# The S5 input product of a hybrid decoder layer, with rows of one 16-channel group by eight steps and 64 states as a column tile

## What was changed

The product now has one group in a matmul instead of a pair: its rows are the 16 channels of one group by all eight positions (128 rows), and its output is the 64 states of this group, a column tile of half the array's width. The two groups of a pair are two column tiles and write the lower and the upper 64 partitions of PSUM. The zeros between the groups of a pair are gone.

- b, bb and bp have 16 channels instead of 32, so DVE's products in `params` and `powers` are half as wide, and b is 256 KB instead of 512 KB.
- `turn_b` has 8 transposes instead of 16, into banks 6 and 7; it waits for `bt_copied` of the ct before instead of `v_copied`. `bt_copy` is one copy of 1024 columns instead of two, and now waits until the product before has been formed, as bt is still one buffer.
- `state_in` has, for each of the 8 combinations of a pair and a part, two matmuls of 65 columns in two column tiles g (64 columns of weights each) in place of the two accumulating ones with 128 columns of weights. So it is 16 matmuls before and after. It waits for `v_copied` of the ct before.
- `unstack` has 8 transfers per ct instead of 4, each into 16 partitions, with pieces of 64 columns (256 bytes).

```diff
-        bb = early.at("bb", [P, 2, PAIRS, 32])
+        bb = early.at("bb", [P, 2, PAIRS, 16])
-        bp = early.at("bp", [P, 2, 4, CH, 32])
-        bt = [early.at(f"bt{n}", [P, 4, 2, P]) for n in range(2)]
-        ust = [early.at(f"ust{n}", [P, 4, 2 * OWN + 1]) for n in range(4)]
+        bp = early.at("bp", [P, 2, 4, CH, 16])
+        bt = early.at("bt", [P, 2, 4, P])
+        ust = [early.at(f"ust{n}", [P, 8, T]) for n in range(4)]
...
-                for a in range(4):
-                    c0, n = P * (3 - a), P + (a == 0)
-                    sp.dma_start(ust[ct][32 * a:32 * a + 32, :, 0:n],
-                                 io["scratch"][ct].rearrange("(q r) c -> r q c", r=32)[:, :, c0:c0 + n]
+                for a in range(CH):
+                    s = CH - 1 - a
+                    c0, n = P * (s % 4) + OWN * (s // 4), OWN + (a == 0)
+                    sp.dma_start(ust[ct][16 * a:16 * a + 16, :, 0:n],
+                                 io["scratch"][ct].rearrange("(g r) c -> r g c", r=16)[:, :, c0:c0 + n]
                                  ).then_inc(sem(f"stacked{ct}"), 16)
...
                 if ct:
-                    pe.wait_ge(sem("v_copied"), ct)
+                    pe.wait_ge(sem("bt_copied"), ct)
...
                 for n in range(2):
                     for q in range(4):
-                        for half in range(2):
-                            c = 2 * q + half
-                            ins = tr(ps[:, 4 + 2 * n + c // 4, P * (c % 4):P * (c % 4) + P],
-                                     bp[:, n, q, 4 * half:4 * half + 4, :].rearrange("p k c -> p (k c)"))
+                        ins = tr(ps[:, 6 + n, P * q:P * q + P], bp[:, n, q, :, :].rearrange("p k c -> p (k c)"))
...
-                pe.wait_ge(sem(f"stacked{ct}"), 16 * 4)
+                pe.wait_ge(sem(f"stacked{ct}"), 16 * CH)
+                if ct:
+                    pe.wait_ge(sem("v_copied"), ct)
                 for q in range(4):
                     for n in range(2):
                         c = 2 * T * (q % 2) + T * n
-                        mm(ps[:, 4 + q // 2, c:c + T], bt[n][:, q, 0, :], ust[ct][:, q, OWN:], start=True, stop=False,
-                           skip_group_check=True)
-                        ins = mm(ps[:, 4 + q // 2, c:c + OWN], bt[n][:, q, 1, :], ust[ct][:, q, 0:OWN], start=False, stop=True,
-                                 skip_group_check=True)
-                ins.then_inc(sem("v_formed"), 1)
+                        for g in range(2):
+                            r = slice(E * g, E * g + E)
+                            ins = mm(ps[r, 4 + q // 2, c:c + T], bt[:, n, q, r], ust[ct][:, 2 * q + g, :], start=True, stop=True)
+                            if q == 3 and n == 1:
+                                ins.then_inc(sem(f"v_formed{g}"), 1)
...
-                for n in range(2):
-                    ins = A(bt[n][:, :, :, :].rearrange("p (b q) h s -> p b (q h s)", b=2), ps[:, 4 + 2 * n:6 + 2 * n, :], ACT.Copy)
-                ins.then_inc(sem("bt_copied"), 1)
+                if ct:
+                    for g in range(2):
+                        act.wait_ge(sem(f"v_formed{g}"), ct)
+                A(bt[:, :, :, :].rearrange("p n q s -> p n (q s)"), ps[:, 6:8, :], ACT.Copy).then_inc(sem("bt_copied"), 1)
...
-                    c = 32 * k
+                    c = 16 * k
```

More of the change, by code:

```diff
@@ L416, in _ @@
             for ct in range(4):
-                ins = nc.gpsimd.memset(ust[ct][:, :, 2 * OWN:], 0.0)
+                ins = nc.gpsimd.memset(ust[ct][:, :, OWN:], 0.0)
             ins.then_inc(sem("stack_zeros"), 1)
@@ L835, in bt_copy @@
                 act.wait_ge(sem("bt_turned"), ct + 1)
-                for n in range(2):
-                    ins = A(bt[n][:, :, :, :].rearrange("p (b q) h s -> p b (q h s)", b=2), ps[:, 4 + 2 * n:6 + 2 * n, :], ACT.Copy)
-                ins.then_inc(sem("bt_copied"), 1)
+                if ct:
+                    for g in range(2):
+                        act.wait_ge(sem(f"v_formed{g}"), ct)
+                A(bt[:, :, :, :].rearrange("p n q s -> p n (q s)"), ps[:, 6:8, :], ACT.Copy).then_inc(sem("bt_copied"), 1)
             def v_copy(ct):
-                act.wait_ge(sem("v_formed"), ct + 1)
+                for g in range(2):
+                    act.wait_ge(sem(f"v_formed{g}"), ct + 1)
                 if ct:
@@ L1059, in params @@
                     unit_square()
-                cf = [v(n).unsqueeze(1).unsqueeze(3).broadcast_to([P, 2, PAIRS, 32]) for n in (CFR, CFI)]
+                cf = [v(n).unsqueeze(1).unsqueeze(3).broadcast_to([P, 2, PAIRS, 16]) for n in (CFR, CFI)]
                 dve.wait_ge(sem("b_in"), 16)
-                w1, w2 = (x[:, :].rearrange("p (n a h) -> p n a h", n=2, a=PAIRS) for x in (t1, t2))
+                w1, w2 = (x[:, 0:512].rearrange("p (n a h) -> p n a h", n=2, a=PAIRS) for x in (t1, t2))
                 cmul(bb[:, 0], bb[:, 1], bb[:, :, :, :], cf[0], cf[1], False, w1, w2, lambda x, n: x[:, n])
@@ L1364, in build_program @@
 def build_program(nc):
-    shapes = {"stream": [N_CHUNKS, P, CHUNK * P], "x": [P, KD, COLS], "vec": [P, N_VEC], "b": [P, 2, PAIRS, 32],
+    shapes = {"stream": [N_CHUNKS, P, CHUNK * P], "x": [P, KD, COLS], "vec": [P, N_VEC], "b": [P, 2, PAIRS, 16],
               "c": [P, 2, PAIRS, 32], "ident": [P, P], "spool": [PBUF, MIX], "sel": [PBUF, 4, T],
@@ L1402, in core_inputs @@
     out["vec"] = np.concatenate([cols[n] for n in VEC], axis=1)
-    b, c = np.zeros((2, E, 2, PAIRS, 2, 16), np.float32), np.zeros((2, E, 2, PAIRS, 2, 16), np.float32)
+    b, c = np.zeros((2, E, 2, PAIRS, 16), np.float32), np.zeros((2, E, 2, PAIRS, 2, 16), np.float32)
     for n, (bn, cn) in enumerate((("ssm_b_re", "ssm_c_re"), ("ssm_b_im", "ssm_c_im"))):
         for g in range(2):
-            b[g, :, n, :, g, :] = a[bn][0].reshape(PAIRS, 2, E, 16)[:, g].transpose(1, 0, 2)
+            b[g, :, n, :, :] = a[bn][0].reshape(PAIRS, 2, E, 16)[:, g].transpose(1, 0, 2)
             c[g, :, n, :, g, :] = a[cn][0].reshape(PAIRS, 2, 16, E)[:, g].transpose(2, 0, 1)
-    out["b"], out["c"] = b.reshape(P, 2, PAIRS, 32), c.reshape(P, 2, PAIRS, 32)
+    out["b"], out["c"] = b.reshape(P, 2, PAIRS, 16), c.reshape(P, 2, PAIRS, 32)
     out["spool"] = a["state_pool"][0, core]
```

## The program it belongs to

```python
step = exp(log_step)[:, None]
lam_bar = exp(lam * step)                      # 32 groups x 64 complex states
b_bar = ((lam_bar - 1.0) / lam)[..., None] * bmat   # 64 states x 16 channels per group
bu = einsum('gph,blgh->blgp', b_bar, u.reshape(B, L, 32, 16))
h  = associative_scan(h_t = lam_bar * h_(t-1) + bu_t)
y  = real(einsum('ghp,blgp->blgh', cmat, h)) + D * u
```

## Baseline

| | |
|---|---|
| median of 3 runs | 327.53 us (325.95 to 341.39) |
| the profiled execution | 325.93 us |
| its span (first to last instruction of the slowest core, core 3) | 324.0 us |
| span of the other cores | 313.7 to 321.5 us |
| PE busy | 303.8 us, 94% of the span |
| PEld busy | 205.7 us, 63% |
| DVE busy | 130.0 us, 40% |
| ACT busy | 42.1 us, 13% |
| moved by DMA | 80.49 MB, 248 GB/s in the mean |

### Its profile

One profiled execution on the slowest core, in us unless ns is written; L12 is line 12 of the kernel. 1 busy time (PEld: TensorE's weight loads), 2 busy tenths in 40 slices (PEclk: granted clock), 3 DMA queues, 4 the chain that ended last, 5 costly groups with the idle time before them and its releaser, 6 DMA issues.

```text
span 324.0 us, 6762 instructions; the slowest of 8 cores (313.7 to 324.0 us)
## 1 busy us (share of the span) xinstructions
PE 303.8 (94%) x2944; PEld 205.7 (63%) x2944; DVE 130.0 (40%) x378; ACT 42.1 (13%) x94; POOL 8.2 (3%) x30
## 2 busy tenths in 40 slices
PE   3789999999999999999989999989999999999990
PEld 3668888899999995633568933544443434565540
DVE  1787989999999300570130014214011100110005
ACT  1000001303120103222220000201101110100020
POOL 0000000000000150000000000000000000000000
PEclk9699999999999999999995589997999999999996
DMA  6899986457553859888999769895999999999300
GB/s 158 255 313 339 213 193 168 98 169 269 160 231 140 285 161 238 290 266 266 293 340 344 288 235 283 278 309 195 273 311 332 356 341 343 349 342 342 135 2 33
DMA packets 16472, 80.49 MB, mean 248 GB/s; under 512 B 2022, under 2 KB 5021, under 8 KB 7868
## 3 DMA queue, kind: packets, MB, share of 16 engines
q1 hardware_dynamic: 14488, 76.56, 73.0%
q10 hardware_dynamic: 1684, 2.94, 3.7%
q0 software_dynamic: 272, 0.57, 0.6%
HBM read 78.18 MB, written 1.88 MB: 247 GB/s over the span
## 4 chain that ended last, share of the span: by engine, by line
PE 66%; DVE 25%; DMA 6%; issue 2%; ACT 1%; DVEq 0%; ACTq 0%
PE ps L533 28%; PE ps L537 15%; PE ps L493 10%; DVE t L964 4%; DVE t L965 4%; DMA bb<-b 4%; PE ps L458 3%; DMA vec<-vec 2%; PE ps L716 2%; DVE bp L966 1%; DVE par L1003 1%; PE ps L629 1%; PE ps L631 1%; DVE bp L967 1%; PE ps L720 1%
## 5 line engine op out<-in xcount | busy, mean ns | idle before, releaser
L493 PE MATMUL ps<-x_all,ring 128*128 128x65 f32 (+4 forms) x544 | 92.5, 330 | 7.1 <-DMA x_all<-x 6.1
L493 PEld LDWEIGHTS ps<-x_all,ring 128*128 128x128 f32 x544 | 82.4, 193 | 15.7 <-issue 6.4
L533 PE MATMUL ps<-ring,x_t 128*32 128x512 f32 (+1 forms) x384 | 47.1, 558 | 0.1
L537 PE MATMUL ps<-ring,x_t 128*32 128x256 f32 x384 | 29.9, 379 | 0.0
L537 PEld LDWEIGHTS ps<-ring,x_t 128*32 128x32 f32 x384 | 13.3, 110 | 24.4 <-issue 23.1
L533 PE MATMUL ps<-ring,f_t 128*32 128x512 f32 x176 | 28.1, 593 | 0.4 <-ACT f_t L922 0.4
L533 PE MATMUL ps<-ring,x_all 128*32 128x512 f32 x192 | 25.8, 595 | 0.0
L1252 DVE SCALAR_TENSOR_TENSOR fa<-ft,ps 128x384 f32<-128x384 f32 (+1 forms) x6 | 3.2, 532 | 55.6 <-ACT ft L908 55.6
L537 PE MATMUL ps<-ring,f_t 128*32 128x256 f32 x176 | 21.6, 379 | 0.0
L1210 DVE BATCH_NORM_STATS2 stat<-ps 128x6 f32<-128x512 f32 x2 | 1.4, 700 | 42.5 <-PE ps L537 42.5
L533 PEld LDWEIGHTS ps<-ring,x_t 128*32 128x32 f32 x384 | 12.8, 110 | 7.7 <-issue 1.1
(11 more groups left out here) (232 smaller groups left out, 329.5 us busy)
## 6 DMA issues: line engine op xcount, KB each, us to landing
ring<-stream SPq DMA_DIRECT2D x67, 1024.0 KB, 10.6
x_all<-x SPq DMA_DIRECT2D x4, 513.0 KB, 10.7
scratch<-u_ssm SPq DMA_DIRECT2D x4, 256.5 KB, 7.5
ring<-stream SPq DMA_DIRECT2D x2, 512.0 KB, 10.7
ust<-scratch SPq DMA_DIRECT2D x12, 64.0 KB, 2.9
bias<-bias ACTq DMA_DIRECT2D x1, 704.0 KB
bb<-b ACTq DMA_DIRECT2D x1, 512.0 KB, 11.9
cw<-c ACTq DMA_DIRECT2D x1, 512.0 KB, 15.4
```

The lines of the kernel that those rows point to most:

```text
L493: ins = mm(out, w, col, start=k == 0, stop=k == blocks - 1, skip_group_check=name == "POOL")
L533: mm(bank(name)[QUAD * q:QUAD * q + QUAD, 0:half], src[:, k, QUAD * g:QUAD * g + QUAD], w[:, half * h:half * h + half], start=first, stop= ...
L537: ins = mm(bank(name, 1)[QUAD * q:QUAD * q + QUAD, 0:dec], src[:, k, T - QUAD:T], w[:, at_:at_ + dec], start=first, stop=last, skip_group_ ...
```

## Measured

Run time went down by 4.3%.

| | before | changed |
|---|---|---|
| median | 327.53 us (325.95 to 342.02, 5 runs) | 314.63 us (310.25 to 328.51, 5 runs) |
| ratio, 95% interval | | 0.9565 [0.9517, 0.9614] |
| the profiled execution | 325.93 us | 310.25 us |
| first panel of U to the first gate (GA), median of the 8 cores | 112.9 us | 101.0 us |
| GA to the attention scores | 9.0 us | 6.4 us |

The prediction had 313.0 us and a range of 309 to 317.5. The ratio is 14.2 us of 326.5, that is 312.3 us; its interval is 12.6 to 15.8 us. The last two rows are differences of the starts of instructions in the trace of each core; they hold all the S5 input work and together are 14.5 us shorter: 11.9 before GA, 2.6 after it. From the scores to the end the cores take 183.1 to 191.6 us before and 188.0 to 191.7 us after (medians 190.6 and 190.4), so the later stages moved as a whole.

The account below looks back on a forecast made before the run. PE's instruction order was taken as the bound; transposes 3.5, product 9.5 and wait 0.5 us sum to 13.5, giving 312.4 us for the profiled execution and a median of 313.0, range 309 to 317.5 us.

Parts of the forecast that it names:

- Transposes: PE's transposes in `turn_b`: eight fewer per ct at 0.109 us each, 0.88 us per ct, 3.5 us in all.
- the sum: All gains together: 3.5 + 9.5 + 0.5 = 13.5 us, from 325.93 to 312.4 us for the profiled execution.
- The product: `state_in` on PE: 32 instructions at 0.029 us, 2.59 us less per ct, 9.5 us in all after division changes.
- going in and out of the division: Changing PE's array division around each product: 0.3 us, except in GA, where tiles of 32 precede it already.
- no overlap: Rival on the product: the two tiles do not overlap, pace 0.058 us, 9.7 us gained, median 317; chance 0.10.
- load and matmul in turn: Rival on the product: load added to matmul, 0.113 us per instruction, no gain on the product, 323.1 us; chance 0.03.
- The wait: PE's one wait for DVE's powers, at `turn_b(2)`: it goes, 0.5 us.
- DVE: Half-width products: 1.6 us less for bb, 2.7 us per `powers`; hidden by PE except in the one wait.
- The SP queue: 16 more `unstack` issues at 0.429 us make weight chunk 8 6.9 us later; 3.2 us margin before Q, cost zero.
- Packets: Rival on `unstack`: 256-byte packets take twice the engine time, 3.6 us beyond chunk 8's margin, median 316.6; chance 0.12.
- The clock: Rival: the clock falls in the S5 stage; half such a fall gives back 5 us, 317.5 us; chance 0.04.
- The end of the chain: After `state_in(3)`: vsb, scan(3) and scores are the same work from the product's end on, so they shift whole.

Follow-up runs that it names:

- experiment 4: The changed kernel with every transposition of `turn_b` issued twice, 16 per `turn_b` as before; median 314.71 us, ratio to before 0.9632.
- Experiment 1: The changed kernel with each product's matmuls reordered, all eight of one column tile, then all eight of the other; median 314.69 us, ratio to before 0.9632.
- experiment 3: The changed kernel with the last complex product of each `powers` done twice on DVE; median 335.18 us, ratio to before 1.026.
- experiment 5: The changed kernel with each `unstack` transfer cut in two, 64 instead of 32; 358.09 us on a second chip, where the kernel before took 367.21.
- experiment 10: The changed kernel with each `powers`' last product doubled, plus four 512-column f32 matmuls on PE ahead of the wait for powers(2); 338.96 us, third chip.
- experiment 6: The changed kernel with KV2, Q and GLU matmuls also split into two column tiles; 330.51 us beside 347.85 for the changed kernel, second chip.
- experiments 6 and 9: The second is experiment 6 with weight chunks 8 and 9 issued ahead of unstack(3); 350.86 us on a third chip, where the kernel before took 353.35.

## Afterwards

### Why the prediction was right, and where its terms were off

- **Transposes.** 0.88 us per ct in the sum, 0.87 measured, and experiment 4 gives the same back. Right.
- **The product.** The sum had 32 x 0.029 + 0.3 = 1.23 us per ct, measured is 1.09: the pace is 0.030, and going in and out of the division costs 1.09 - 31 x 0.030 = 0.16 us instead of 0.3. The gain is 4 x 2.43 = 9.7 us instead of 9.5. The pace came from four tiles of 32 and one tile of 64, neither the form in question; that half of one and twice the other met at the measured pace was an inference that held, not a reading. Experiment 1 shows the end without overlap at 0.054, and the rivals of no overlap and of load and matmul in turn are out.
- **The wait.** It is gone on every core. The sum had the 0.5 us of core 3 alone, where the eight cores had 0.5 to 1.3, 1.1 in the median: the wait of one core was taken for that of all. 3.5 + 9.7 + 1.1 is 14.3 us; the stages say 14.5 and the ratio 14.2. The sum's 13.5 lies inside the interval of the ratio, so it is the stages, not the whole time, that show this term. (The prediction also read PE as busy without a hole from 60 to 300 us. On core 3 it waited 3.9 us there, in five waits of which this is one; the four others, up to 1.6 us each, are not part of the change, and the changed kernel has waits of the same sizes.)
- **DVE.** 13.1 us less work against 12.4 in the sum (1.6 + 4 x 2.7), and powers(2) ready at 76.15 on core 2. That it is hidden is right. What it is worth was read too low: to cost it at the one wait holds only because it is halved with PE's work. With most of its saving in `powers` taken back the kernel is 23 us slower (experiment 3), 4 us of it by the wait and the rest by the clock.
- **The SP queue.** That it hides was right; the term was only half right. Chunk 8 was to be issued 6.9 us later. It is by 7.3 us on core 2 (68.82 to 76.13), but by nothing on core 3 (72.16 to 72.17), and from 0 to 10.4 us over the cores, 4.8 in the mean. The sum added up issues as if the queue did nothing else, but between them it waits for u on its way to the scratch tensor, and on core 3 the first unstack came 8.9 us earlier than before (36.50 instead of 45.40). How much of the 0 to 10.4 is this and how much the difference between two executions is not shown. One issue is 0.431 us in the median as put, but up to 0.787, and the eight of unstack(3) took 3.97 us on core 2 instead of 3.4. The cover was put at 3.2 us and is 3.8 at the least, 4.5 on core 2. It is the thin one all the same: 32 more issues bring a wait of 10.49 us (experiment 5).
- **Packets.** 0.028 us each, where that rival needed twice 0.036. It is out.
- **The clock.** It kept 1.00 through the S5 stage, so the forecast held. But this rival was mispriced: half of core 1's advantage, 5 us, was put on a fall. Where it did fall for long (experiments 3 and 5), it cost 11 to 21 us. The rival should have been tied to an idle PE ahead of panels of 65 columns; from such a wait the change is 1.8 us of DVE's cover and 3.8 us of the queue's away on the cores with the least.
- **The end of the chain.** The scan and the scores shift whole; the wait for them is 0.39 us. GA to scores shortens by 2.6 us, all of it the product, which took 3.72 us there before, between matmuls in other divisions of the array, and takes 1.08.

### What to carry to other kernels

An f32 matmul with few moving columns (65 here) and 128 columns of weights is bound by loading its weights: two column tiles of 64 in turn halve the load and overlap, 0.110 us per 128 columns against 2 x 0.030. Make the engines that feed it faster by the same share in the same change; here half the transposes, half of DVE's widths and no zeros go together, and the split alone was worth 2.4 of 14 us. And price a short wait of PE not by its length alone but by the clock after it: ahead of load-bound panels, waits of 3.5 to 3.8 us cost 18 to 21 us through the clock on four of eight cores.

### What the runs showed of the hardware that was not expected

- After an idle PE the granted clock can stay at 0.50 for about 40 us although PE is busy throughout, in panels of 65 columns (experiment 3, four of eight cores), and for some 25 us after a longer wait (experiment 5, core 0). Four matmuls of 512 columns in place of the idleness kept it at 1.00 on all cores (experiment 10).
- Two column tiles with the same 128 rows overlap, weight loads included: 0.030 us per instruction in turn and 0.054 in the same tile.
- A transfer of half the size takes the SP queue as long to issue: in the median 0.426 us at 16 KB (experiment 5), 0.431 at 32 KB (the changed kernel), 0.429 at 64 KB.
- In experiments 6 and 9, at 0.030 us per instruction, PE waited in Q for something that is neither the ring nor another engine, at the same two instructions whatever the order of the chunks. Its cause is open. So is whether KV2, Q and GLU in column tiles beat the changed kernel: first panel to GA is shorter by 1 to 4 us in experiment 6 and GLU by 3.3 us at a clock of 0.50, and the whole times of those experiments scatter by more than that.
